# One window of distance bias per token, and a memory projection in plain float32, in an eight-core encoder layer

## The chip, the cores and the metric

The kernel is one layer of a streaming encoder, run on all eight cores of one Trainium2 chip. The sequence of 512 tokens is cut into eight parts of 64; each core computes its own part of the output and exchanges nothing with the others. The metric is the device time of the slowest core, in microseconds (us).

## The reference, cut to what matters

```python
mh = rms_norm(mem, norm_mem[l])
mkv = jnp.einsum("bmd,de->bme", mh, w_mem_kv[l])      # mem: 256 tokens x 1024
mk, mv = jnp.split(mkv, 2, axis=-1)                   # 256 x 512 each
mk = rms_norm(mk.reshape(bsz, MEM_LEN, MEM_HEADS, MEM_HD), mk_norm[l])
...
rel = (kj - (WIN_CHUNKS - 1) * CHUNK) - qi            # distance of key and query
bias = rel_bias.astype(jnp.float32)[t5_buckets(rel)]  # a number per head and distance
scores = jnp.where(valid[None, :, None, None, None, :], scores + bias, NEG_INF)
```

Around these stand a gated convolution branch, a sliding-window attention with eight heads, the cross-attention over the 256 memory tokens, three sigmoid gates, the merge, an output projection, and a feed-forward part with its own convolution. All weights are float32.

## The kernel before

All five engines run programs written out by hand that meet at semaphores. Weights arrive in **pieces** of 128 rows x 2048 numbers (1 MB, four blocks of 512 columns), on one queue that SyncE issues in a fixed order: q (four half pieces), kv, mk (2), mv (2), mq (2), conv (6), gate (12), branch, wo, up, down. They land in a ring of seven `stage` slots; SyncE issues a load once the piece seven places earlier has let its slot go (`load`, L393).

A piece meets its activations on TensorE in one of two ways. A **whole** piece (`whole`, L188: q, kv, a few of up and down) is read from `stage` as plain float32, one matmul for each block of 512 columns; its slot is free when TensorE is done with it. Any other piece is **split**: ScalarE rounds it into `w_hi` (L734), VectorE writes the remainder `w_lo` (L984), and TensorE runs three matmuls in float32r (`matmul3`, L469, lines L470 to L472): high by high, high by low, low by high. Its slot is free when VectorE has made `w_lo`. `w_hi` and `w_lo` have four slots, freed by TensorE.

The memory tokens are treated likewise. TensorE turns them (L507), VectorE multiplies by the gain (`take_gained`, L1001), ScalarE makes `mem_hi` (L748) and VectorE `mem_lo` (L1012), for four blocks of 512 columns. `project_memory` (L519) then handles the two mk pieces and the two mv pieces, each with two groups of 128 memory tokens by four blocks: 24 matmuls for a piece.

The table of distance biases is eight rows of 257 numbers. TensorE makes it (`relvec`, L540), VectorE copies it out (L1057), ScalarE's queue stores it in DRAM (L779) and loads it back as `rel_flip` (L792): for each of 66 tokens and each of eight heads one stretch of 192 numbers, shifted by one number from token to token. VectorE adds the mask to it (L1095) and later the scores (L1105).

VectorE's program is one line of work. Behind L1095 stand in it: the split of mq's first piece, the eight additions of scores (L1105), the maximum (L1114), the split of mq's second piece, the squares of mk's heads (L1022, L1023), and, after a root on GpSimd (L920), the two products that make `mk_n` (L1029). TensorE turns `mk_n` (the eight transposes at L590, recorded at L507) between the mq projection and the first conv piece, and nothing behind it in its program can start earlier.

Of the kernel before, what the change touches and what calls it, by code (L numbers as in the profile page):

```python
# [17 lines left out]
P = 128  # L18
CORES = 8
SEQ, D, MEM = 512, 1024, 256  # L20
KD = D // P
HD, NH, NKV, MH, MHD = 64, 8, 2, 4, 128
# [12 lines left out]
T = OWN + HALO  # L35
TK = 3 * CHUNK
Q0 = TK - T
TC, C0 = T + HALO, Q0 - HALO
TILES = ((0, P), (P, TK))
REL = TK + T - 1  # L40
QB = 4

KV = NKV * HD
KP, COLS = KD // 2, 512
# [5 lines left out]
GAIN_SLOTS = 3  # L50
# [137 lines left out]
def whole(piece):  # L188

    return (piece[0] in ("q", "kv") or (piece[0] == "up" and piece[1] % 2 and piece[-1])  # L190
            or (piece[0] == "down" and DOWN[piece[-1]][0][0] >= WHOLE_ROWS))
# [13 lines left out]
def trunk(nc, x_in, mem_in, tables_in, rows_in, rel_in, w_q, w_kv, w_mk, w_mq, w_mv, w_conv, w_gate,  # L205
          w_branch, w_o, w_up, w_down, out):
    f32, f32r = mybir.dt.float32, mybir.dt.float32r
    ALU, ACT, AX = mybir.AluOpType, mybir.ActivationFunctionType, mybir.AxisListType
# [3 lines left out]
    with ctx:  # L212
        def sb(name, shape, dt=f32):
            return ctx.enter_context(nc.sbuf_tensor(name, shape, dt))

        def sem(name):
            return ctx.enter_context(nc.semaphore(name))
# [57 lines left out]
        squared = cut(COLS)  # L275
        with nc.sbuf_tensor("mem_hi", [P, KD, MEM], f32r) as mem_hi, nc.sbuf_tensor("mem_lo", [P, KD, MEM], f32r) as mem_lo:
            pass
        sig, merged, merge_tmp = sb("sig", [P, 3 * KD, T]), sb("merged", [P, KD, T]), sb("merge_tmp", [P, QB, T])
        y_parts = sb("y_parts", [P, D])
        sb("rest_of_mem_hi_lo", [P, 2 * KD * MEM - (4 * KD + QB) * T - 2 * COLS])  # L280

# [7 lines left out]
        bias, probs = cut(NH, TK, parts=T, back=attention_width - QB * TC - 2 * QB * T - 2 * NH * TK), cut(NH, TK, parts=T)  # L289
        rel_flip = probs  # L290
        junk = cut(D, back=attention_width - QB * TC - 2 * QB * T - NH * TK)
        rel_row = cut(REL, parts=NH, back=attention_width - QB * TC - 2 * QB * T - 2 * NH * TK)
        rel_sb = cut(NH + REL, parts=BUCKETS)
        gain_slots = [mv_t[:, 0, :], mv_t[:, 1, :], cut(COLS, back=attention_width - QB * TC - 2 * QB * T)]
        cut(0, back=attention_width - QB * TC - 2 * QB * T)
# [34 lines left out]
        for n in range(4):  # L330
            at_b, at_t = slice(n % 2 * QB, (n % 2 + 1) * QB), slice(n // 2 * P, (n // 2 + 1) * P)
            slot = gain_slots[n % GAIN_SLOTS].rearrange("p (a c) -> p a c", c=P)
            GAINED.append(("gain_mem", slot, mem_hi[:, at_b, at_t], mem_lo[:, at_b, at_t], at_b))
        for n in range(2):
# [14 lines left out]
        own_hi_ready, own_split = sem("own_hi_ready"), sem("own_split")  # L349
        gain_hi, gain_split = sem("gain_hi"), sem("gain_split")  # L350
        squares, mean_ready, root_ready = sem("squares"), sem("mean_ready"), sem("root_ready")
# [11 lines left out]
        def wait_taken(engine, name):  # L363

            engine.wait_ge(taken[BANK[name]], NTH[name])
# [77 lines left out]
        def _(pe):  # L443
# [13 lines left out]
            def split_piece(piece):  # L457

                s = SPLITS.index(piece)
                pe.wait_ge(lo_dve, s + 1)  # L460
                return w_hi[:, s % SPLIT_SLOTS, :], w_lo[:, s % SPLIT_SLOTS, :]
# [7 lines left out]
            def matmul3(dst, x_hi, x_lo, hi, lo, first, last):  # L469
                nc.tensor.matmul(dst, x_hi, hi, start=first, stop=False)  # L470
                nc.tensor.matmul(dst, x_hi, lo, start=False, stop=False)  # L471
                return nc.tensor.matmul(dst, x_lo, hi, start=False, stop=last)  # L472
# [46 lines left out]
            def project_memory(name, part, ps):  # L519

                hi, lo = split_piece((name, "piece", part))
                for t in range(2):
                    at_t = slice(t * P, (t + 1) * P)
                    for k in range(KP):
                        kk, at_k = part * KP + k, slice(k * COLS, (k + 1) * COLS)
                        last = matmul3(ps[t][:, :], mem_hi[:, kk, at_t], mem_lo[:, kk, at_t], hi[:, at_k], lo[:, at_k],
                                       kk == 0, kk == KD - 1)
                signal((name, "piece", part), last)
# [30 lines left out]

            pe.wait_ge(gain_split, 4)  # L560
            ps = [bank_for(("mk", t)) for t in range(2)]
# [111 lines left out]

            pe.wait_ge(gain_split, 5)
            project(("up", 0), m_hi, m_lo, parts=(0,))
            turn_x2(1)
            project(("up", 1), m_hi, m_lo, parts=(0,))
            pe.wait_ge(gain_split, 6)
            project(("up", 0), m_hi, m_lo, parts=(1,))
# [41 lines left out]
        def _(act_):  # L721
# [23 lines left out]

            def take_gained_hi(n):
                wait_taken(act_, ("gain", n))
                nc.scalar.activation(GAINED[n][2], GAINED[n][1], ACT.Copy).then_inc(gain_hi, 1)  # L748

            def take(name, dst, src, scale=1.0):  # L750
# [32 lines left out]

            for n in MEM_INPUTS:
                take_gained_hi(n)
            for t in range(2):
# [4 lines left out]
            act_.wait_ge(squares, 4)  # L791
            act_.dma_start(rel_flip, bass.AP(tensor=rel_dram.tensor, offset=0, ap=[[1, T], [REL, NH], [1, TK]]))\  # L792
                .then_inc(relflip_in, 16)
# [175 lines left out]
        def _(dve):  # L969
# [3 lines left out]
            def then(ins):  # L973

                chain[0] += 1
                ins.then_inc(dve_chain, 1)
                dve.wait_ge(dve_chain, chain[0])
# [15 lines left out]
            def take_gained(n):  # L993

                gain, dst, _, _, at_b = GAINED[n]
                _, count, width = dst.shape
                if n == MEM_INPUTS[GAIN_SLOTS]:
                    dve.wait_ge(gain_split, 1)
                dve.wait_ge(pe_done, DONE[("gain", n)])
                a = PARAM_AT[gain]  # L1000
                nc.vector.tensor_tensor(dst, blocks(("gain", n), width, count),  # L1001
                                        params[:, a + at_b.start:a + at_b.stop].unsqueeze(2).broadcast_to([P, count, width]),
                                        ALU.mult).then_inc(taken[BANK[("gain", n)]], 1)

            def take_gained_lo(n):

                if n not in MEM_INPUTS:
                    wait_taken(dve, ("gain", n))
                    then(nc.vector.tensor_copy(GAINED[n][2], GAINED[n][1]))
                else:  # L1010
                    dve.wait_ge(gain_hi, n - len(X_INPUTS) + 1)
                nc.vector.tensor_tensor(GAINED[n][3], GAINED[n][1], GAINED[n][2].bitcast(f32), ALU.subtract)\  # L1012
                    .then_inc(gain_split, 1)
# [49 lines left out]

            for n in MEM_INPUTS[:3]:
                take_gained(n)
            take_gained_lo(MEM_INPUTS[0])
            take_gained(MEM_INPUTS[3])
            for n in MEM_INPUTS[1:]:
                take_gained_lo(n)
            r = RAWS.index(("raw", ("q",))) % TOK_SLOTS  # L1070
# [340 lines left out]
```

## Time and profile before

| | |
|---|---|
| median of the two timed runs | 289.73 us (289.29 and 290.17) |
| the profiled execution | 288.78 us |
| its span on the slowest core (core 0) | 286.8 us |
| spans of the eight cores | 285.0 to 286.8 us |
| TensorE busy, core 0 | 261.0 us (91%) |
| VectorE busy | 212.6 us (74%) |
| ScalarE busy | 164.4 us (57%) |
| bytes moved | 76.41 MB, 266 GB/s over the span |

The span runs from the first to the last instruction of a core. A matmul's record lasts longer than the distance to the next one, since matmuls overlap in the array, so costs of matmuls are read from the distance of their starts. A plain float32 matmul leaves two records, a float32r one leaves one. The granted clock is the share of TensorE's 2.4 GHz that it was given: 0.50 is the 1.2 GHz level, 1.00 is 2.4 GHz, and 0.81 is a value between that this trace shows from about 80 to 243 us. An engine that is idle off the path costs nothing.

### The profile page before, as it was taken

How to read it: one execution, taken by the hardware profiler on the slowest of the kernel's cores; microseconds unless marked ns; L12 is line 12 of the kernel's file. 1: busy time of each engine (PE TensorE's matmuls, PEld its weight loads, DVE VectorE, ACT ScalarE, POOL GpSimd, SP SyncE). 2: the span in 40 equal slices, each digit the busy share in tenths (PEclk: the TensorE clock that was granted, in tenths of full speed). 3: DMA queues.
4: the chain of work that ended last, by engine and by line, in shares of the span. 5: the costliest groups of instructions: out<-in, count | busy, mean ns of one | idle time of the engine just before them, and what ended most of it. 6: DMA issues, size and time to landing. Idle time of an engine off the chain costs nothing.

```text
span 286.8 us, 3026 instructions; the slowest of 8 cores (285.0 to 286.8 us)
## 1 busy us (share of the span) xinstructions
PE 261.0 (91%) x1076; PEld 157.2 (55%) x1076; DVE 212.6 (74%) x294; ACT 164.4 (57%) x203; POOL 32.3 (11%) x45
## 2 busy tenths in 40 slices
PE   0699799973799999999999999999999999996894
PEld 0337577851566466756666665546464646474552
DVE  0318880697999977777759998886878787999932
ACT  2407854039567838576657787374656565788310
POOL 0000510006042000000000000101121111125100
PEclk9999899999598888888888888888888888999999
DMA  6999999844299877979997798829797969899901
GB/s 132 255 347 324 335 338 344 315 166 147 58 358 314 295 287 263 311 218 302 316 328 234 291 329 295 275 81 323 267 310 278 324 260 329 308 332 255 359 13 37
DMA packets 12470, 76.41 MB, mean 266 GB/s; under 512 B 1390, under 2 KB 2408, under 8 KB 4008
## 3 DMA queue, kind: packets, MB, share of 16 engines
q1 hardware_dynamic: 11632, 75.50, 78.9%
q10 hardware_dynamic: 824, 0.72, 1.0%
q8 instruction: 8, 0.13, 0.2%
q14 instruction: 6, 0.05, 0.0%
HBM read 75.95 MB, written 0.27 MB: 266 GB/s over the span
## 4 chain that ended last, share of the span: by engine, by line
PE 66%; DVE 16%; DMA 12%; issue 2%; ACT 2%; POOL 1%; SPq 0%; ACTq 0%; DVEq 0%
PE bank L470 16%; PE bank L472 16%; PE bank L471 16%; PE bank L483 10%; DMA attention<-distance_bias_dram 8%; DVE w_lo L984 7%; DMA stage<-w_q_dram 4%; PE bank L507 3%; PE bank L698 2%; DVE up_t L1273 2%; DVE inputs L1029 1%; PE bank L621 1%; DVE attention L1105 1%; ACT attention L744 1%; DVE attention L1001 1%
## 5 line engine op out<-in xcount | busy, mean ns | idle before, releaser
L984 DVE TENSOR_TENSOR w_lo<-stage,w_hi 128x2048 fp32r<-128x2048 f32 (+1 forms) x62 | 138.0, 2250 | 8.1 <-ACT w_hi L734 7.9
L734 ACT ACTIVATE w_hi<-stage 128x2048 fp32r<-128x2048 f32 (+1 forms) x62 | 114.8, 1868 | 14.1 <-PE bank L472 9.6
L470 PE MATMUL bank<-w_hi,h_hi 128*66 128x512 f32 (+1 forms) x180 | 80.3, 446 | 1.9 <-DVE w_lo L984 1.9
L472 PE MATMUL bank<-w_hi,h_lo 128*66 128x512 f32 (+1 forms) x180 | 77.3, 429 | 0.0
L471 PE MATMUL bank<-w_lo,h_hi 128*66 128x512 f32 (+1 forms) x180 | 77.2, 429 | 0.0
L470 PEld LDWEIGHTS bank<-w_hi,h_hi 128*66 128x66 f32 (+1 forms) x180 | 27.7, 154 | 20.9 <-issue 3.0
L472 PEld LDWEIGHTS bank<-w_hi,h_lo 128*66 128x66 f32 (+1 forms) x180 | 27.6, 153 | 19.2 <-issue 0.4
L471 PEld LDWEIGHTS bank<-w_lo,h_hi 128*66 128x66 f32 (+1 forms) x180 | 27.7, 154 | 16.9 <-issue 1.6
L483 PE MATMUL bank<-stage,h_f 128*66 128x512 f32 x56 | 30.8, 701 | 1.6 <-DMA stage<-w_q_dram 1.6
L752 ACT ACTIVATE tok<-bank,stat 66x512 f32<-66x512 f32 x14 | 9.6, 683 | 39.3 <-PE bank L472 20.1
L920 POOL TENSOR_TENSOR stat<-stat,neg_half 128x2 f32<-128x2 f32 (+3 forms) x7 | 11.0, 1583 | 161.2 <-DVE stat L1017 161.2
L1273 DVE SCALAR_TENSOR_TENSOR up_t<-bank,params,up_t 128x64 f32<-128x64 f32 x88 | 18.9, 277 | 0.7
L706 PE MATMUL bank<-w_hi,act_pair 128*128 128x512 f32 x38 | 15.7, 412 | 3.6 <-DVE w_lo L984 3.5
L483 PEld LDWEIGHTS bank<-stage,h_f 128*66 128x66 f32 x56 | 8.5, 162 | 18.1 <-issue 17.2
L507 PEld LDWEIGHTS bank<-params,tok 66*128 66x128 f32 (+1 forms) x108 | 11.7, 152 | 6.4 <-issue 1.1
L1264 DVE TENSOR_SCALAR up_t<-bank,params 128x64 f32<-128x64 f32 x22 | 6.5, 338 | 11.5 <-ACT up_t L882 11.4
L707 PE MATMUL bank<-w_lo,act_pair 128*128 128x512 f32 x38 | 15.0, 395 | 0.0
L470 PE MATMUL bank<-w_hi,mem_hi 128*128 128x512 f32 x32 | 13.4, 420 | 1.6 <-DVE w_lo L984 1.6
L949 POOL TENSOR_TENSOR act<-up_t 128x128 f32<-128x128 f32 x11 | 6.9, 631 | 70.7 <-ACT up_t L889 70.7
L471 PE MATMUL bank<-w_lo,mem_hi 128*128 128x512 f32 x32 | 13.3, 417 | 0.0
L472 PE MATMUL bank<-w_hi,mem_lo 128*128 128x512 f32 x32 | 13.3, 415 | 0.0
L507 PE MATMUL bank<-params,tok 66*128 66x66 f32 (+1 forms) x108 | 11.9, 239 | 0.0
(127 smaller groups left out, 224.6 us busy)
## 6 DMA issues: line engine op xcount, KB each, us to landing
stage<-w_up_dram SPq DMA_DIRECT2D x22, 1024.0 KB, 7.5
stage<-w_gate_dram SPq DMA_DIRECT2D x12, 1024.0 KB, 7.3
stage<-w_down_dram SPq DMA_DIRECT2D x8, 1024.0 KB, 11.3
stage<-w_conv_dram SPq DMA_DIRECT2D x6, 1024.0 KB, 17.3
stage<-w_branch_dram SPq DMA_DIRECT2D x6, 1024.0 KB, 6.4
stage<-w_o_dram SPq DMA_DIRECT2D x4, 1024.0 KB, 6.7
stage<-w_down_dram SPq DMA_DIRECT2D x5, 512.0 KB, 9.5
stage<-w_q_dram SPq DMA_DIRECT2D x4, 512.0 KB, 11.7
```

Of the source, the lines that this page charges most:

```text
L470: nc.tensor.matmul(dst, x_hi, hi, start=first, stop=False)
L471: nc.tensor.matmul(dst, x_hi, lo, start=False, stop=False)
L472: return nc.tensor.matmul(dst, x_lo, hi, start=False, stop=last)
L483: last = nc.tensor.matmul(ps[0:x_f.shape[2], :], x_f[:, kk, :], w[:, k * COLS:(k + 1) * COLS], start=(kk == 0), stop=(kk == of * count - 1))
L507: last = nc.tensor.transpose(ps[0:width, c * rows_:(c + 1) * rows_], src, ident[0:rows_, 0:rows_])
L706: nc.tensor.matmul(down[half][:, :], act_pair[:, b, :], hi[:, at_k], start=(b == 0), stop=False)
L707: last = nc.tensor.matmul(down[half][:, :], act_pair[:, b, :], lo[:, at_k], start=False, stop=False)
L734: nc.scalar.activation(w_hi[:, s % SPLIT_SLOTS, 0:WIDTH[PIECES[n]]], staged(n), ACT.Copy).then_inc(hi_ready, 1)
L752: nc.scalar.activation(dst, src, ACT.Copy, scale=scale).then_inc(taken[BANK[name]], 1)
L920: nc.gpsimd.tensor_tensor(s, s, neg_half[:, 0:s.shape[1]], ALU.pow).then_inc(root_ready, 1)
L984: nc.vector.tensor_tensor(w_lo[:, s % SPLIT_SLOTS, part], staged(PIECES.index(SPLITS[s])), w_hi[:, s % SPLIT_SLOTS, part].bitcast(f32), AL ...
L1273: ins = nc.vector.scalar_tensor_tensor(out=t, in0=blocks(("up", i), T)[:, c, tap:tap + OWN], scalar=param("ffn_taps", tap * 2 * FB + featu ...
```

## The change

`whole` takes the mk and mv pieces in, so they are not split, and `project_memory` runs one plain float32 matmul where three float32r ones stood. `mem_hi` and `mem_lo` give way to one float32 tensor `mem_f`, into which `take_gained` writes at once; ScalarE's copies and VectorE's remainders for it are gone. The load of the distance table becomes one stretch of 1991 numbers per token (`FLIP`: seven rows of 257 and 192 more), which holds the same windows; VectorE's addition reads them at a stride of 257.

```diff
-    return (piece[0] in ("q", "kv") or (piece[0] == "up" and piece[1] % 2 and piece[-1])
+    return (piece[0] in ("q", "kv", "mk", "mv") or (piece[0] == "up" and piece[1] % 2 and piece[-1])
...
-        with nc.sbuf_tensor("mem_hi", [P, KD, MEM], f32r) as mem_hi, nc.sbuf_tensor("mem_lo", [P, KD, MEM], f32r) as mem_lo:
+        with nc.sbuf_tensor("mem_f", [P, KD, MEM], f32) as mem_f:
...
-        rel_flip = probs
+        FLIP = (NH - 1) * REL + TK
+        rel_flip = cut(NH, REL, parts=T, back=attention_width - QB * TC - 2 * QB * T - NH * TK)
+        rel_window = attention[0:T, attention_width - QB * TC - 2 * QB * T - NH * TK:][:, 0:FLIP]
...
-            GAINED.append(("gain_mem", slot, mem_hi[:, at_b, at_t], mem_lo[:, at_b, at_t], at_b))
+            GAINED.append(("gain_mem", mem_f[:, at_b, at_t], None, None, at_b))
...
-                hi, lo = split_piece((name, "piece", part))
+                w = whole_piece((name, "piece", part))
...
-                        last = matmul3(ps[t][:, :], mem_hi[:, kk, at_t], mem_lo[:, kk, at_t], hi[:, at_k], lo[:, at_k],
-                                       kk == 0, kk == KD - 1)
+                        kk = part * KP + k
+                        last = nc.tensor.matmul(ps[t][:, :], mem_f[:, kk, t * P:(t + 1) * P], w[:, k * COLS:(k + 1) * COLS],
+                                                start=(kk == 0), stop=(kk == KD - 1))
...
-            pe.wait_ge(gain_split, 4)
+            for n in MEM_INPUTS:
+                wait_taken(pe, ("gain", n))
...
-            for n in MEM_INPUTS:
-                take_gained_hi(n)
+            act_.wait_ge(mem_loaded, 16)
...
-            act_.dma_start(rel_flip, bass.AP(tensor=rel_dram.tensor, offset=0, ap=[[1, T], [REL, NH], [1, TK]]))\
+            act_.dma_start(rel_window, bass.AP(tensor=rel_dram.tensor, offset=0, ap=[[1, T], [1, FLIP]]))\
...
-            for n in MEM_INPUTS[:3]:
+            for n in MEM_INPUTS:
                 take_gained(n)
-            take_gained_lo(MEM_INPUTS[0])
-            take_gained(MEM_INPUTS[3])
-            for n in MEM_INPUTS[1:]:
-                take_gained_lo(n)
```

How the order of instructions changes is shown at three places (line numbers differ by a few between the two kernels).

TensorE, from the turn of q to the second mk piece, before; three lines repeat for each block:

```order
L507 MATMUL bank<-params,tok 128x66 x3
L470 MATMUL bank<-w_hi,mem_hi 128x512 [waits taken4,lo_dve,taken3,gain_split]
L471 MATMUL bank<-w_lo,mem_hi 128x512
L472 MATMUL bank<-w_hi,mem_lo 128x512
...
L566 MATMUL bank<-params,attention 128x128 [waits taken5,k_normed]
L566 MATMUL bank<-params,attention 128x64
L470 MATMUL bank<-w_hi,mem_hi 128x512 [waits lo_dve]
```

The same place with the change:

```order
L506 MATMUL bank<-params,tok 128x66 x3
L524 MATMUL bank<-stage,mem_f 128x512 [waits taken3,taken0,taken4,taken7,w_loaded5,taken6,taken5]
L524 MATMUL bank<-stage,mem_f 128x512 x7
L565 MATMUL bank<-params,attention 128x128 [waits taken5,k_normed]
L565 MATMUL bank<-params,attention 128x64
L524 MATMUL bank<-stage,mem_f 128x512 [waits w_loaded6]
```

24 matmuls of a piece became eight, and the wait is for the loaded piece (`w_loaded`) and the four gained blocks (`taken`), no longer for VectorE's remainders (`lo_dve`, `gain_split`).

VectorE, from the mean of k's heads to mq's first split, before:

```order
L1017 TENSOR_SCALAR stat<-stat 128x4 [waits dve_chain]
L1035 TENSOR_SCALAR attention<-bank,params 128x264 [waits pe_done]
L984 TENSOR_TENSOR w_lo<-stage,w_hi 128x2048 [waits hi_ready]
L1029 TENSOR_TENSOR attention<-attention,stat 128x128 [waits root_ready]
L1029 TENSOR_TENSOR attention<-attention,stat 64x128
L984 TENSOR_TENSOR w_lo<-stage,w_hi 128x2048 [waits hi_ready]
L1035 TENSOR_SCALAR attention<-bank,params 128x192 [waits pe_done]
L1095 TENSOR_TENSOR attention<-attention,rows 66x8x66 [waits rows_loaded,relflip_in]
L1095 TENSOR_TENSOR attention<-attention,rows 66x8x2
L1095 TENSOR_TENSOR attention<-attention,rows 66x8x124
L984 TENSOR_TENSOR w_lo<-stage,w_hi 128x2048 [waits hi_ready,dve_chain]
```

The same place with the change:

```order
L1007 TENSOR_SCALAR stat<-stat 128x4 [waits dve_chain]
L1025 TENSOR_SCALAR attention<-bank,params 128x264 [waits pe_done]
L1019 TENSOR_TENSOR attention<-attention,stat 128x128 [waits root_ready]
L1019 TENSOR_TENSOR attention<-attention,stat 64x128
L1025 TENSOR_SCALAR attention<-bank,params 128x192 [waits pe_done]
L1081 TENSOR_TENSOR attention<-attention,rows 66x8x66 [waits rows_loaded,relflip_in]
L1081 TENSOR_TENSOR attention<-attention,rows 66x8x2
L1081 TENSOR_TENSOR attention<-attention,rows 66x8x124
L979 TENSOR_TENSOR w_lo<-stage,w_hi 128x2048 [waits hi_ready,dve_chain]
```

The two mv splits are gone from here, the two mk splits from just ahead of it; the order of the rest is kept.

SyncE, the loads of mv to gate, before and (from the fourth row) with the change:

```order
L402 DMA stage<-w_mq_dram 128x2048 [waits pe_done] x2
L402 DMA stage<-w_conv_dram 128x2048 [waits pe_done]
L402 DMA stage<-w_conv_dram 128x2048 [waits lo_dve] x5
...
L401 DMA stage<-w_mq_dram 128x2048 [waits pe_done] x2
L401 DMA stage<-w_conv_dram 128x2048 [waits pe_done] x5
L401 DMA stage<-w_conv_dram 128x2048 [waits lo_dve]
```

Four of the conv loads now wait until TensorE has finished with the mk and mv pieces, where VectorE's split let them go.

## Rows read from the trace of the kernel before

**Rows 1.** Chain that ended last, 22 to 78 us: start, length, what

```profile
28.79 23.93 DMA attention<-distance_bias_dram
...
54.67 2.29 DVE w_lo L984
...
68.97 3.83 DVE inputs L1029 x2
```

**Rows 2.** Waits, 24 to 76 us: engine, line, releaser, us in total, times, longest

```profile
DVE attention L1095 <- DMA attention<-distance_bias_dram: 10.8, 1, 10.8
...
PE bank L470 <- DVE w_lo L984: 1.6, 1, 1.6
...
PE bank L507 <- DVE inputs L1029: 5.6, 1, 5.6
```

**Rows 3.** Windows of core 0: stretch, us, engines' busy us, clock, DMA share, GB/s

```profile
36.00:53.00 17.00, 17.00 (x79) 13.21 (x78) 6.13 (x9) 6.91 (x5) 1.01 (x1) 0.98 1.00 342
62.00:77.00 15.00, 7.57 (x29) 4.40 (x28) 13.38 (x13) 13.32 (x25) 4.35 (x2) 0.79 0.23 73
77.00:115.00 38.00, 38.00 (x179) 22.93 (x177) 33.94 (x42) 24.12 (x30) 4.88 (x2) 0.84 0.87 298
```

**Rows 4.** TensorE's timeline, core 0: start, us, line, operation, tiles, records

```profile
30.87 0.46 PE L507 MATMUL bank<-params,tok 66*128 66x66 f32 x4
40.19 0.47 PE L566 MATMUL bank<-params,attention 128*128 128x128 f32 x2
46.36 2.22 PE L577 MATMUL bank<-attention 64*66 64x192 f32 x16
48.51 0.50 PE L470 MATMUL bank<-w_hi,mem_hi 128*128 128x512 f32 x1
59.81 0.40 PE L470 MATMUL bank<-w_hi,h_hi 128*66 128x512 f32 x1
72.85 1.97 PE L507 MATMUL bank<-params,inputs 128*128 128x128 f32 x8 [5.57 <-DVE inputs L1029]
84.84 2.27 PE L603 MATMUL bank<-attention 128*66 128x256 f32 x8
276.00 5.31 PE L698 MATMUL bank<-stage,act 128*128 128x512 f32 x12
```

**Rows 5.** The chain once more: a split block, a whole up piece, both at 0.81

```profile
183.41 0.26 PE bank L470
186.56 4.20 PE bank L483 x8
```

**Rows 6.** TensorE's timeline on core 3: kv, turn of q, first mscore

```profile
24.60 8.95 PE L554 MATMUL bank<-stage,h_f 128*128 128x256 f32 x32 [2.17 <-DMA stage<-w_kv_dram]
33.48 0.46 PE L507 MATMUL bank<-params,tok 66*128 66x66 f32 x4
...
83.83 0.43 PE L603 MATMUL bank<-attention 128*66 128x256 f32 x1
```

**Rows 7.** Spans of the cores

```profile
core 0: 286.8 us, clock 0.877
...
core 3: 285.7 us, clock 0.875
```

**Rows 8.** Timeline of ScalarE: mem's squares, table load, mv's second split

```profile
26.39 1.04 ACT L744 ACTIVATE attention<-inputs 128x1024 f32<-128x1024 f32 x1
28.79 0.31 ACTq L792 DMA_DIRECT2D attention<-distance_bias_dram  x1
37.01 1.92 ACT L734 ACTIVATE w_hi<-stage 128x2048 fp32r<-128x2048 f32 x1 [2.18 <-DMA stage<-w_mv_dram]
```

**Rows 9.** Windows of TensorE's clock, core 0: stretch, us, busy, clock, DMA

```profile
74.00:76.00 2.00, 1.68 (x6) 0.50 0.00 0
...
84.00:85.00 1.00, 1.00 (x6) 0.96 1.07 442
...
243.00:244.00 1.00, 1.00 (x8) 0.87 1.21 328
```

More of the change, by code:

```diff
@@ L279, in trunk @@
         y_parts = sb("y_parts", [P, D])
-        sb("rest_of_mem_hi_lo", [P, 2 * KD * MEM - (4 * KD + QB) * T - 2 * COLS])
         attention_width = TK + QB * T + 4 * KV + 2 * COLS + 2 * NH * TK + QB * TC + 2 * QB * T
@@ L293, in trunk @@
         rel_sb = cut(NH + REL, parts=BUCKETS)
-        gain_slots = [mv_t[:, 0, :], mv_t[:, 1, :], cut(COLS, back=attention_width - QB * TC - 2 * QB * T)]
         cut(0, back=attention_width - QB * TC - 2 * QB * T)
@@ L331, in trunk @@
             at_b, at_t = slice(n % 2 * QB, (n % 2 + 1) * QB), slice(n // 2 * P, (n // 2 + 1) * P)
-            slot = gain_slots[n % GAIN_SLOTS].rearrange("p (a c) -> p a c", c=P)
-            GAINED.append(("gain_mem", slot, mem_hi[:, at_b, at_t], mem_lo[:, at_b, at_t], at_b))
+            GAINED.append(("gain_mem", mem_f[:, at_b, at_t], None, None, at_b))
         for n in range(2):
@@ L349, in trunk @@
         own_hi_ready, own_split = sem("own_hi_ready"), sem("own_split")
-        gain_hi, gain_split = sem("gain_hi"), sem("gain_split")
+        gain_split = sem("gain_split")
         squares, mean_ready, root_ready = sem("squares"), sem("mean_ready"), sem("root_ready")
@@ L519, in project_memory @@
             def project_memory(name, part, ps):
-                hi, lo = split_piece((name, "piece", part))
+                w = whole_piece((name, "piece", part))
                 for t in range(2):
-                    at_t = slice(t * P, (t + 1) * P)
                     for k in range(KP):
-                        kk, at_k = part * KP + k, slice(k * COLS, (k + 1) * COLS)
-                        last = matmul3(ps[t][:, :], mem_hi[:, kk, at_t], mem_lo[:, kk, at_t], hi[:, at_k], lo[:, at_k],
-                                       kk == 0, kk == KD - 1)
+                        kk = part * KP + k
+                        last = nc.tensor.matmul(ps[t][:, :], mem_f[:, kk, t * P:(t + 1) * P], w[:, k * COLS:(k + 1) * COLS],
+                                                start=(kk == 0), stop=(kk == KD - 1))
                 signal((name, "piece", part), last)
@@ L671, in _ @@
             project(("wo", 1), m_hi, m_lo, parts=(1,), halfway=lambda: turn_x2(0))
-            pe.wait_ge(gain_split, 5)
+            pe.wait_ge(gain_split, 1)
             project(("up", 0), m_hi, m_lo, parts=(0,))
@@ L677, in _ @@
             project(("up", 1), m_hi, m_lo, parts=(0,))
-            pe.wait_ge(gain_split, 6)
+            pe.wait_ge(gain_split, 2)
             project(("up", 0), m_hi, m_lo, parts=(1,))
@@ L744, in square @@
                 nc.scalar.activation(out, src, ACT.Square, accum_out=total).then_inc(squares, 1)
-            def take_gained_hi(n):
-                wait_taken(act_, ("gain", n))
-                nc.scalar.activation(GAINED[n][2], GAINED[n][1], ACT.Copy).then_inc(gain_hi, 1)
             def take(name, dst, src, scale=1.0):
@@ L996, in take_gained @@
                 _, count, width = dst.shape
-                if n == MEM_INPUTS[GAIN_SLOTS]:
-                    dve.wait_ge(gain_split, 1)
                 dve.wait_ge(pe_done, DONE[("gain", n)])
@@ L1005, in take_gained_lo @@
             def take_gained_lo(n):
[L1007 to L1011, printed above, removed]
+                wait_taken(dve, ("gain", n))
+                then(nc.vector.tensor_copy(GAINED[n][2], GAINED[n][1]))
                 nc.vector.tensor_tensor(GAINED[n][3], GAINED[n][1], GAINED[n][2].bitcast(f32), ALU.subtract)\
```

## The prediction

> **What bounds the kernel now.** I first read the busy shares and the windows. TensorE is busy 91% of the span; from 77 us on it never rests (38.00 of 38.00 us in the stretch to 115, with VectorE at 33.9 and the DMA engines at 0.87), while between 62 and 77 it works 7.6 of 15 us and the weights hardly flow (73 GB/s against 342 in the stretch 36 to 53) [rows 3]. So the kernel is bound by TensorE's sum of work, plus one hole. The list of waits names the hole: TensorE waits 5.6 us for L1029, the product that makes `mk_n`, and VectorE had waited 10.8 us for the distance table [rows 2]. The chain ties the two together: the table's load takes 23.93 us, from 28.79 to 52.72, and behind it VectorE goes through the bias, both mq splits, the scores and the squares until `mk_n` is done at 72.8 [rows 1], when TensorE's turns start [rows 4]. From the table's landing to the end of `mk_n` is 72.8 - 52.7 = 20.1 us, without a long gap. The hole also costs clock: at 74 to 76 us the granted clock is 0.50, the 1.2 GHz level, after the engine had idled [rows 9].
>
> **The matmuls.** A split block on 128 memory tokens takes three matmuls. From the first mv matmul at 48.51 to the first mq one at 59.81 are 48 of them, so 11.30 / 48 = 0.235 us each and 0.71 us for three [rows 4]. A plain float32 one of the same size is at L698: twelve records, two for each matmul, in 5.31 us. The last record outlasts its distance to the next by 0.16, so (5.31 - 0.16) / 6 = 0.86 us [rows 4]. The change thus adds 0.15 us to each of 32 blocks, 4.9 us of TensorE's time. This part alone makes the bounding engine slower.
>
> The Trainium skill (FP8 and Floating Point Precision, TensorE Precision Notes) says that true float32 takes four passes through the array. By that, estimated, the ratio of one plain matmul to the three would be 4 to 3, or 1.33; the rows give 0.86 / 0.71 = 1.21. The rows decide, and by the page's ratio the addition would be 7.5 us.
>
> **The other engines.** ScalarE loses four splits of about 1.9 us, VectorE four of 2.3 us, and the four copies and four remainders of the memory go. All that lies beside TensorE's work, but for one wait: the 1.6 us ahead of the first mk matmul [rows 2] was for `w_lo`, and the piece and the gained blocks are there by then.
>
> **The table.** ScalarE runs mem's squares at 26.39 and issues the load at 28.79 [rows 8], behind the copies of the memory. Without them the squares start when q is taken at about 23, so the load goes out near 25.4. Its cost is unknown, and I bound it from both sides. In packets: 528 stretches took 23.93 us [rows 1] beside a full stream of 8 KB weight rows; 66 stretches at that price per stretch are 3.0 us. In bytes: it is 66 x 1991 x 4 = 526 KB where it was 406 KB, so 31.0 us. I take 3 to 8 us, nearer the packets, because 406 KB in 24 us is a twentieth of the 342 GB/s that flow in that time, so it was not bytes that held it. A landing by 34 us is ahead of L1095's turn, which VectorE reaches behind kT at about 39.
>
> **When `mk_n` comes.** VectorE does the bias 39 to 41 and the first mq split by 45 (mv's second piece landed at 37.0 [rows 8]; mq's follow at 3 us a piece). The scores' matmuls end at 47.6 by the sum below, VectorE's additions at 49, its maximum at 51.6, the second split at 54, the squares at 57, the root at 58.6, `mk_n` at 62.4. All are durations as they stand in the 20.1 us.
>
> **TensorE's sum on core 0.** From the turn of q at 30.87: the turn 0.3, four pieces of 8 x 0.86 = 27.5, kT 0.4, the scores 2.15 (46.36 to 48.51), mq 24 x 0.235 = 5.65: 36.0 us, so the turns of `mk_n` could start at 66.9, with 4.5 us to spare, where they start at 72.85. From there to the first mscore matmul are 12.0 us (72.85 to 84.84) [rows 4], some 4.8 of them at the low clock, which I count at 2.2 too long; without a hole they take 9.8. So mscore stands at 76.7, **8.1 us earlier**.
>
> **The slowest core.** The time is that of the slowest core, and core 3 shows why the gain is smaller. It waited 2.17 us for kv and then ran kv in 8.95 us, so its turn of q starts at 33.48; before, the hole swallowed that, and its mscore at 83.83 was no later than elsewhere [rows 6]. With no hole it comes at 33.48 + 36.0 + 9.8 = 79.3, 4.5 us earlier, and its span of 285.7 [rows 7] becomes 281.2, against 278.7 for core 0. The slowest core falls from 286.8 by 5.6 us if a kv wait of that size is there again, by about 7.4 if not. I take 6.5. The profiled execution at 288.78 would become 282.3; the median shown is 0.95 above it, hence **283.2 us**.
>
> **What is moved in SyncE's queue.** Four conv loads wait for TensorE's end with mk and mv. By the sum those ends are 38, 45, 54 and 61 us; the fourth and fifth conv loads leave then, and all that stands behind them in the queue, the sixth and gate, from 61.3 on at 3 us each. Their splits are due from 67 us, their matmuls from 76: 8 us or more in hand. I cost this at nothing, covered by that lead.
>
> **The rivals.**
> *The table still lands late, by its bytes.* Issued at 25.4 and 31.0 us long, it lands at 56.4, `mk_n` ends at 76.5, and the hole opens wider: 3.7 us later than now. 288.78 + 3.7 and the 0.95 give 293.4: slower than before. It decides from a landing at 46.8 on (66.9 - 20.1), and turns the gain into a loss from 52.7 on. Against it speaks the rate above. Chance 0.08.
> *The clock falls earlier.* The granted clock falls to 0.81 at 85 us on core 0, after the hole, and is back to 1.00 at 244 [rows 9]. With no hole TensorE works on without rest from 31, and plain float32 suffers most: four blocks of an up piece take 4.20 us at 0.81, 1.05 each, against 0.86; a split matmul takes 0.26 against 0.235 [rows 5]. If the fall comes at the start of mv (47.6) and its end stays, that is 16 x 0.19 + 60 x 0.03 = 4.8 us back: 288.0; if its end moves with it, about 285. Chance 0.15. This case's trace speaks against it by the 30 us of dense work before the hole at full clock.
> The Trainium skill (TensorE: Matmul & The Clock Gate, Seeing it yourself) has a limiter that takes a die to 13/16 within about 5 to 20 us of dense matmuls on a third core and holds it while the load lasts. By that rule the fall belongs in the float32 stretch and the result to this rival; the trace shows the 0.81, but not at that time after the first dense work.
> *The clock falls later or not at all.* Each split matmul past 77 us would gain 0.03 of 0.26, up to 18 us in 158; VectorE, near 0.89 of the stretch to 115, would take the bound at some 12. 270 to 279, chance 0.05.
> *A weight piece is late.* The conv loads that now wait for TensorE cost 2 to 3 us at 76 us: 285.5. The lead of 8 us speaks against. Chance 0.08.
>
> **How the numbers follow.** The forecast has 0.64, with its own range 280.5 to 285.5. About 2% (283.9) is what a measurement here tells from no change, and it cuts through my case: I put 0.44 of the 0.64 below it. With 0.05 and a little of the early clock (0.03) that is 0.52 for faster, 0.04 for slower (the wide end of the late table, 295.5), 0.44 between. For 8 in 10 the range reaches into the early clock and the late piece and leaves out the late table and the lasting full clock: 279.5 to 288.5.
>
> **What would show it.** Right: no wait of VectorE on the table, or under 2 us; TensorE without a wait for L1029 and at full clock from 31 to 80; mk and mv blocks 0.86 us apart; mscore at 75 to 79 on all cores, with spans that now differ with their kv waits. Wrong: a landing past 47 us, 0.81 ahead of 67 us, ScalarE waiting on `w_conv`, or a later stretch that gives the lead back.

## The result, and the profile after

The changed kernel takes **263.86 us** (median of 11 executions, 263.21 to 264.76). The kernel before, beside it on the same chip, took 289.68 (10 executions, 288.61 to 293.16). The ratio is 0.911, with a 95% interval of 0.909 to 0.913. The forecast was 283.2 with a range from 279.5 to 288.5, so the gain is four times the one forecast.

For all counts below: in some executions, called *fallen* here, the granted clock of TensorE falls to 0.81 for some 160 us on two, four, six or all cores; the fallen cores then have a mean granted clock of 0.81 to 0.93 (most 0.87 to 0.89), and all cores of an unfallen execution have 0.97 or more.

The page of the changed kernel, slowest core: span, busy times (share, instructions), the clock in 40 slices, the packets, and the queue that carries the distance table.

```profile
span 261.9 us, 2943 instructions; the slowest of 8 cores (259.8 to 261.9 us)
...
PE 243.4 (93%) x1044; PEld 138.3 (53%) x1044; DVE 200.9 (77%) x286; ACT 154.8 (59%) x195; POOL 30.9 (12%) x45
...
PEclk9999999999999999999999999999999999999999
...
DMA packets 12008, 76.53 MB, mean 292 GB/s; under 512 B 1390, under 2 KB 1880, under 8 KB 3546
...
q10 hardware_dynamic: 362, 0.84, 1.2%
```

The table's queue has 462 packets less, which is 528 stretches less 66. The clock row is the surprise: no slice is under nine tenths of full speed, where 23 of the 40 slices before were at eight tenths. The spans by core, which answer to [rows 7], say the same of all eight:

```profile
core 0: 259.8 us, clock 0.998
...
core 2: 261.9 us, clock 1.000
...
core 3: 260.5 us, clock 0.999
```

Windows of core 2, which answer to [rows 3] (stretch, us, busy us of TensorE, its weight loads, VectorE, ScalarE and GpSimd with their counts, granted clock, DMA share, GB/s):

```profile
36.00:53.00 17.00, 17.00 (x53) 8.01 (x52) 10.89 (x18) 6.38 (x11) 0.00 (x0) 1.00 0.81 297
62.00:77.00 15.00, 15.00 (x74) 9.40 (x73) 13.90 (x11) 12.02 (x10) 2.98 (x1) 1.00 0.88 269
77.00:115.00 38.00, 38.00 (x204) 23.56 (x203) 34.34 (x39) 28.16 (x40) 1.90 (x1) 1.00 1.00 333
115.00:184.00 69.00, 66.77 (x314) 38.44 (x313) 60.19 (x69) 49.81 (x53) 2.01 (x5) 1.00 0.92 316
184.00:247.00 63.00, 59.48 (x253) 34.88 (x252) 59.48 (x109) 43.69 (x54) 14.71 (x28) 1.00 0.99 334
```

The hole is gone (15.00 of 15.00 us busy between 62 and 77), and from 115 us on TensorE has short rests, 3.7 us of them in five waits for VectorE's splits: VectorE, at 59.48 of the last 63.00, begins to share the bound. TensorE's timeline on core 2, which answers to [rows 4] (start, us, line, operation, tiles, records):

```profile
30.79 0.47 PE L506 MATMUL bank<-params,tok 66*128 66x66 f32 x4
31.09 7.08 PE L524 MATMUL bank<-stage,mem_f 128*128 128x512 f32 x16
38.01 0.48 PE L565 MATMUL bank<-params,attention 128*128 128x128 f32 x2
38.42 7.13 PE L524 MATMUL bank<-stage,mem_f 128*128 128x512 f32 x16
45.48 2.22 PE L576 MATMUL bank<-attention 64*66 64x192 f32 x16
47.63 14.00 PE L524 MATMUL bank<-stage,mem_f 128*128 128x512 f32 x32
61.07 0.79 PE L469 MATMUL bank<-w_hi,h_hi 128*66 128x512 f32 x1
...
67.07 1.04 PE L506 MATMUL bank<-params,inputs 128*128 128x128 f32 x8
76.48 1.89 PE L602 MATMUL bank<-attention 128*66 128x256 f32 x8
```

From the turn of q to the turns of `mk_n` are 67.07 - 30.79 = 36.3 us, without one wait. The first mscore matmul stands at 76.48; before it stood at 84.84 on the slowest core. From there to the end of the span are 261.9 - 76.48 = **185.4 us**, where they were 286.8 - 84.84 = **202.0**. So of the 24.9 us between the two spans, 8.4 lie ahead of mscore and 16.5 behind it, where the change moved nothing: there only the clock differs.

The other two engines, core 2. First ScalarE's table load and its first mq split ([rows 8] before), then VectorE's mask on the table, its maximum and its two products for `mk_n`:

```profile
25.15 0.30 ACTq L787 DMA_DIRECT2D attention<-distance_bias_dram  x1
...
41.49 1.91 ACT L733 ACTIVATE w_hi<-stage 128x2048 fp32r<-128x2048 f32 x1 [9.76 <-DMA stage<-w_mq_dram]
```

```profile
38.86 1.88 DVE L1081 TENSOR_TENSOR attention<-attention,rows 66x528 f32<-66x528 f32 x3
...
51.39 0.16 DVE L1103 TENSOR_TENSOR stat<-rows,stat 66x8 f32<-66x8 f32 x1
...
58.48 3.83 DVE L1019 TENSOR_TENSOR inputs<-inputs,stat 128x512 f32<-128x512 f32 x2 [1.45 <-POOL stat L915]
```

VectorE's row on the table has no bracket: it waited for nothing. `mk_n` is done at 58.48 + 3.83 = 62.3, 4.8 us ahead of its turn.

### The profile page after: what moved, and what is told of

It reads as the page before. It is cut to its first block, busy times and chain, and to the rows that moved or that the text cites. A ratio compares the mean times of both kernels' runs of the same rounds, so it can differ in the third digit from the quotient of the medians.

```text
span 261.9 us, 2943 instructions; the slowest of 8 cores (259.8 to 261.9 us)
## 1 busy us (share of the span) xinstructions
PE 243.4 (93%) x1044; PEld 138.3 (53%) x1044; DVE 200.9 (77%) x286; ACT 154.8 (59%) x195; POOL 30.9 (12%) x45
## 4 chain that ended last, share of the span: by engine, by line
PE 68%; DVE 19%; issue 6%; DMA 4%; ACT 2%; SPq 0%; ACTq 0%
PE bank L469 12%; PE bank L471 12%; PE bank L470 12%; DVE w_lo L979 11%; PE bank L524 11%; PE bank L482 9%; PE bank L506 4%; DMA stage<-w_q_dram 4%; PE bank L552 3%; DVE up_t L1259 3%; PE bank L697 2%; ACT w_hi L733 1%; PE bank L620 1%; DVE up_t L1250 1%; PE bank L576 1%
## 5 line engine op out<-in xcount | busy, mean ns | idle before, releaser
L979 DVE TENSOR_TENSOR w_lo<-stage,w_hi 128x2048 fp32r<-128x2048 f32 (+1 forms) x58 | 128.9, 2244 | 8.0 <-ACT w_hi L733 7.8
L733 ACT ACTIVATE w_hi<-stage 128x2048 fp32r<-128x2048 f32 (+1 forms) x58 | 107.3, 1868 | 18.2 <-DMA stage<-w_mq_dram 9.8
L469 PE MATMUL bank<-w_hi,h_hi 128*66 128x512 f32 (+1 forms) x180 | 74.1, 412 | 1.6 <-DVE h_lo L1210 1.3
L471 PE MATMUL bank<-w_hi,h_lo 128*66 128x512 f32 (+1 forms) x180 | 70.9, 394 | 0.0
L470 PE MATMUL bank<-w_lo,h_hi 128*66 128x512 f32 (+1 forms) x180 | 70.9, 394 | 0.0
L471 PEld LDWEIGHTS bank<-w_hi,h_lo 128*66 128x66 f32 (+1 forms) x180 | 24.6, 137 | 17.1
L470 PEld LDWEIGHTS bank<-w_lo,h_hi 128*66 128x66 f32 (+1 forms) x180 | 24.7, 137 | 15.3 <-issue 1.5
L524 PE MATMUL bank<-stage,mem_f 128*128 128x512 f32 x64 | 28.2, 596 | 0.0
L524 PEld LDWEIGHTS bank<-stage,mem_f 128*128 128x128 f32 x64 | 11.9, 190 | 14.2 <-issue 14.1
L944 POOL TENSOR_TENSOR act<-up_t 128x128 f32<-128x128 f32 x11 | 7.4, 671 | 62.4 <-ACT up_t L884 62.4
L506 PEld LDWEIGHTS bank<-params,tok 66*128 66x128 f32 (+1 forms) x108 | 10.9, 142 | 5.6 <-issue 1.0
L705 PEld LDWEIGHTS bank<-w_hi,act_pair 128*128 128x128 f32 x38 | 7.1, 188 | 8.1 <-issue 6.8
```

The lines of the kernel that those rows point to most:

```text
L506: last = nc.tensor.transpose(ps[0:width, c * rows_:(c + 1) * rows_], src, ident[0:rows_, 0:rows_])
L524: last = nc.tensor.matmul(ps[t][:, :], mem_f[:, kk, t * P:(t + 1) * P], w[:, k * COLS:(k + 1) * COLS], start=(kk == 0), stop=(kk == KD - 1))
L705: nc.tensor.matmul(down[half][:, :], act_pair[:, b, :], hi[:, at_k], start=(b == 0), stop=False)
L733: nc.scalar.activation(w_hi[:, s % SPLIT_SLOTS, 0:WIDTH[PIECES[n]]], staged(n), ACT.Copy).then_inc(hi_ready, 1)
L979: nc.vector.tensor_tensor(w_lo[:, s % SPLIT_SLOTS, part], staged(PIECES.index(SPLITS[s])), w_hi[:, s % SPLIT_SLOTS, part].bitcast(f32), AL ...
```

## The experiments

### The two halves apart

Each half of the change was run by itself. The first keeps all splits and changes the table's load alone. Since `rel_window` lies under other buffers, it waits for the memory's splits:

```diff
-            act_.dma_start(rel_flip, bass.AP(... ap=[[1, T], [REL, NH], [1, TK]]))
+            act_.wait_ge(gain_split, 3)
+            act_.dma_start(rel_window, bass.AP(... ap=[[1, T], [1, FLIP]]))
```

> Only the load of the distance table is changed (one stretch per token); mk and mv stay split in float32r. Two theories on why the granted clock no longer falls to 0.81. THE HOLE: the fall follows TensorE's rest of about 6 us and its restart on all cores, so whatever takes the hole away keeps the clock. THE KIND: the 96 float32r matmuls on 128 memory tokens are what brings the fall, and plain float32 avoids it. The hole: clock near 1.00 all along, time 258 to 263 us (the changed kernel's 263.9 less up to 4.9 us, as the split blocks take 0.71 us where plain ones take 0.86). The kind: fall at about 80 us as before, 282 to 284 us (289.7 less the hole of 6 to 7 us).

Measured: 262.91 (262.48 to 263.13), ratio 0.908 (0.905 to 0.911). It was run again beside the whole change on two more chips.

> The changed kernel once more, on one chip with the next three and with the kernel before. Three theories now. THE REST: the fall of the clock to 0.81 follows a rest of TensorE of several us. THE KIND: float32r work on 128 memory tokens raises the chance of a fall, plain float32 does not. THE CHIP: how easily the clock falls differs between chips, so only kernels of one chip can be compared. All three: no fall here, 263 to 265 us.

> The window load alone, mk and mv split in float32r, no rest. The rest: no execution with a fallen pair of cores, 262 to 264 us. The kind: falls in some or most executions, median 276 to 280 us if in more than half. On a chip where the clock hardly falls both give 262 to 264 us.

> The changed kernel on one more chip. Both the rest and the kind: no or hardly any falls, 263 to 265 us, whatever the chip does with the kernel before.

> The window alone, mk and mv in float32r, no rest. If the kernel before falls beside it in nearly all executions (as on chips 0 and 5): no falls, 262 to 264 us. If it falls in a quarter to a half of them (as on 6 and 15) and the kind matters there: falls in a third or more, 276 to 280 us in those. If only the rest counts: no falls on any chip.

On chip 0 the window alone took 263.07 (262.31 to 263.82) and the whole change 263.87 (263.34 to 264.12); on chip 8 it was 263.43 (262.43 to 264.49) and 263.58 (263.19 to 264.46). The load alone does all that the change does; the float32 half brings nothing that can be measured, and by the medians costs 0.8 us at most. Why it doesn't cost the 4.9 us of added matmuls is seen in TensorE's timeline of the window alone, core 1. These are its rests between 30 and 78 us (brackets: idle time before the row, and what ended it), with the turns of `mk_n`:

```profile
31.97 0.47 PE L472 MATMUL bank<-w_hi,mem_hi 128*128 128x512 f32 x1 [0.88 <-DVE w_lo L987]
...
38.60 0.53 PE L568 MATMUL bank<-params,attention 128*128 128x128 f32 x2 [0.82 <-DVE attention L1032]
...
63.85 1.04 PE L509 MATMUL bank<-params,inputs 128*128 128x128 f32 x8
66.02 0.42 PE L472 MATMUL bank<-w_hi,h_hi 128*68 128x512 f32 x1 [1.13 <-DVE w_lo L987]
...
75.11 1.94 PE L605 MATMUL bank<-attention 128*66 128x256 f32 x8 [0.35 <-DVE attention L1038]
```

The changed kernel has no such rest on that core. Its turns of `mk_n` stand at 66.68 there, 2.8 us later, but its mscore at 76.09, only 1.0 later; behind mscore both need 185.4 us (260.5 - 75.11 and 261.5 - 76.09). So plain float32 adds 4.9 us of matmuls and takes away waits for VectorE: the change pays with one engine what it saves on another.

The second half alone: the changed kernel with the old load of 528 stretches.

```diff
-            act_.dma_start(rel_window, bass.AP(... ap=[[1, T], [1, FLIP]]))
+            act_.dma_start(rel_flip[:, :, 0:TK], bass.AP(... ap=[[1, T], [REL, NH], [1, TK]]))
```

> Only mk and mv are changed to plain float32; the table is loaded in 528 stretches as before, but issued at about 25 us. Landing at 25.2 + 23.9 = 49 us, mk_n ready at 69 us, TensorE there at 65 to 67 us: a short hole of 2 to 4 us. The kind: no fall, 266 to 268 us. The hole: undecided by size; if a short hole is enough the fall is back and the time is 284 to 287 us, if not 266 to 268 us. A fall here would speak against the kind.

Measured: 269.75, with four of five executions at 269.3 to 269.9 and one fallen at 284.32; ratio 0.931 (0.928 to 0.934). VectorE waits 10.9 us for the table again, and TensorE rests 2.7 us ahead of `mk_n`. A window of its core 5:

```profile
70.00:74.00 4.00, 3.28 (x12) 2.02 (x11) 4.00 (x3) 2.49 (x2) 0.00 (x0) 0.51 1.01 330
```

Even this rest of 2.7 us, which ends at 69.6, is followed by some 7 us at half clock (0.50 from 74 to 76 too), yet in four executions of five the clock doesn't go to 0.81. So it is not the late table as such that costs 16 us, and the rest became the suspect.

### The rest of TensorE, filled and put back

The kernel before, with 24 matmuls of no use ahead of the wait for `mk_n`; they write into a bank that is overwritten:

```diff
+            spare = bank_for(("mkT", 0))
+            for n in range(24):
+                nc.tensor.matmul(spare[0:T, :], own_hi[:, n % KD, :], mem_hi[:, n % 4 * 2:n % 4 * 2 + 2, :], ...)
             pe.wait_ge(mk_normed, 2)
```

> The kernel before with 24 further float32r matmuls (66 x 512, into a bank that is free then, their results overwritten) just ahead of the wait for mk_n: TensorE works through the 5.6 us in which it waited; everything else, the late table included, stays. The hole: no fall, 268 to 272 us (289.7 less 18 us for 158 us at full clock and 2 us for the warm restart). The kind: fall as before, 287 to 290 us.

> The kernel before with the rest filled by 24 matmuls, mk and mv in float32r. The rest: no falls, 271 to 273 us, however often the kernel before falls beside it. The kind: falls about as often as in the kernel before, 271 to 290 us.

Measured: 271.59 (271.08 to 272.88), ratio 0.939 (0.933 to 0.944), and 271.95 (271.15 to 272.88) on chip 0. **Useless work makes the kernel 17 us faster.** TensorE's timeline of core 1 shows a first rest that stays (3.18 us, for mq's second split), the filling, and the first mscore:

```profile
64.35 0.45 PE L470 MATMUL bank<-w_hi,h_hi 128*66 128x512 f32 x1 [3.18 <-DVE w_lo L987]
...
68.46 5.95 PE L590 MATMUL bank<-mem_hi,h_hi 128*66 128x512 f32 x24
...
84.30 1.94 PE L606 MATMUL bank<-attention 128*66 128x256 f32 x8 [0.35 <-DVE attention L1038]
```

mscore is as late as before, and the span of this core is 269.8: behind mscore it takes 185.5 us, where the changed kernel takes 185.4, with the program of the kernel before. First the long stretch in the kernel before (core 0), then the hole and the long stretch in this one (core 1); columns as in [rows 3]:

```profile
85.00:240.00 155.00, 155.00 (x653) 89.54 (x652) 126.15 (x166) 98.33 (x119) 9.99 (x21) 0.81 0.84 283
```

```profile
62.00:77.00 15.00, 12.65 (x52) 7.67 (x53) 13.38 (x13) 12.96 (x25) 4.35 (x2) 0.89 0.20 74
...
85.00:240.00 155.00, 152.67 (x724) 89.05 (x723) 140.24 (x198) 112.39 (x139) 14.43 (x30) 1.00 0.94 316
```

At 1.00 the stretch holds 724 matmul records in place of 653. The weights still hardly flow between 62 and 77 us (74 GB/s, 73 before), so it was not the transfers' restart that brought the fall.

The other way round: the changed kernel with a rest put back at the same place, by five slow operations of GpSimd that TensorE waits for.

```diff
+            pool.wait_ge(pe_done, DONE[("mq", "piece", 1)])
+            for n in range(5):
+                ins = nc.gpsimd.tensor_tensor(idle[...], ident[:, 0:NH], ident[:, 0:NH], ALU.pow)
+            ins.then_inc(rested, 1)
...
+            pe.wait_ge(rested, 1)
             pe.wait_ge(mk_normed, 2)
```

> The changed kernel with a rest of TensorE put back ahead of the turns of mk_n: it waits for five short operations on GpSimd that start when the mq projection ends, 5 to 8 us. The hole: the fall to 0.81 is back within 15 us of the restart, 284 to 290 us. The kind: no fall, 270 to 273 us (263.9 and the rest itself, with a slow restart).

Measured: 276.44 in one execution and 292.2 to 292.9 in three, which are fallen (7 of 16 pairs of cores). The list of waits, core 5:

```profile
PE bank L508 <- POOL idle L930: 10.0, 1, 10.0
```

The unfallen 276.44 is the rest's direct price, 12.6 us over the change's 263.86: ten of rest, and 2.6 that I put down to the half clock behind it. The other 16 come with the fall. Weights flowed all through this rest. On this chip (5) and with it on chips 0 and 8, the kernel before fell in 27 of 29 executions, and the kernels whose longest rest in their traces, behind the start, is at most 3.4 us (the change, the window alone, the float32 half alone, the filled ones, the hybrid below) in one of 49, which is that of the float32 half. On chip 5 the fall thus goes with the long rest ahead of the turns of `mk_n` in both directions, and on chip 0 it goes when the rest is filled. On chip 8 neither was run; there the kernels without the rest differ from the one before in more than the rest.

### Other chips, other counts

The next question was how long a rest must be, and whether its place matters. The same edit with three operations and with one, and three ahead of the fourth gate block, at 118 us:

> The changed kernel with a rest of TensorE of about 6 us ahead of the turns of mk_n (three operations of about 2 us on GpSimd), the length that the kernel before had there. If the rest and the restart bring the fall, several cores of each execution show a mean clock of 0.87 to 0.89 and spans 15 to 18 us above the others, and the median is 284 to 290 us. If the fall needs something else of the kernel before, all cores stay at 0.98 or more and the time is 271 to 273 us.

> The same with one operation, a rest of about 2 us. If any gap brings the fall: 282 to 286 us. If only a rest does that is long enough to take the granted clock to 0.50 ahead of the restart: 265.5 to 267 us, all cores at 0.99 or more.

> The changed kernel with the rest of 6 us moved to the fourth gate column block, at about 115 us, in the middle of float32r work on 66 tokens. If a rest brings the fall wherever it stands, the clock falls on several cores from about 125 us on and the median is 280 to 288 us. If what matters is the place behind the memory projection, no fall and 270 to 273 us.

And, to get the best of both halves, the window alone with only mk's first piece in plain float32, which covers the first split's wait (the gained memory is kept once more in float32 for it, under the last slot of `w_lo`, which VectorE leaves alone until TensorE is done):

```diff
-    return (piece[0] in ("q", "kv") or
+    return (piece[0] in ("q", "kv") or piece == ("mk", "piece", 0) or
```

> One stretch per token, and plain float32 for mk's first piece alone: it needs no split and can start at once; the other three pieces stay split and take 0.71 us a block instead of 0.86. No hole, so no fall. TensorE's sum: 3 x 8 x 0.15 = 3.7 us less than the changed kernel, 1.6 to 2 us less than with the window alone (no wait for the first split, no slow restart behind it): 260 to 261.5 us. If instead a later wait takes these back, 262.5 to 264 us.

These four ran on chip 15, where even the kernel before fell in only 11 of 23 executions. Measured: rest of 6.8 us, 273.60, none of 10 fallen; rest of 3.6 us, 270.07, one of 5; rest of 8.4 us at the gate, 275.45, one of 10. The hybrid fell in **7 of 8** (276.9 to 287.1, and 264.12 once), without a long rest: behind the start no core of its trace rests longer than 3.0 us. Its cores 1 and 2 in one execution, and windows of core 1:

```profile
core 1: 274.7 us, clock 0.888
core 2: 261.3 us, clock 0.998
```

```profile
40.00:43.00 3.00, 3.00 (x14) 2.46 (x13) 2.27 (x2) 2.44 (x2) 0.00 (x0) 0.99 1.01 333
43.00:44.00 1.00, 1.00 (x5) 0.82 (x4) 1.00 (x5) 0.18 (x1) 0.00 (x0) 0.81 1.00 344
...
202.00:203.00 1.00, 1.00 (x5) 0.61 (x4) 1.00 (x1) 0.00 (x0) 0.00 (x0) 0.83 1.10 352
203.00:204.00 1.00, 1.00 (x6) 0.54 (x4) 0.48 (x1) 0.00 (x0) 0.00 (x0) 1.00 0.96 311
```

Here the clock falls at 43 us, ahead of the scores, in the middle of busy work (3.00 of 3.00 us ahead of it), and comes back at 203, also in busy work. A rest does stand shortly ahead, but a short one: 1.2 us on this core, which ends at 38.3, and 0.9 on core 0, which fell with it. Cores 3, 4 and 7 rest 2.1, 2.5 and 3.0 us at the same place and don't fall. So my theory that only a long rest brings the fall is false.

On chip 0 the same hybrid did not fall:

> mk's first piece plain, three pieces in float32r, no rest; it fell in seven of eight executions on another chip than the first four kernels. The rest: no falls, 260.5 to 262 us. The kind: falls as often as with the window alone. A fall much more often than there would point to the change of kind from one matmul to the next.

Measured: 265.45 (262.35 to 266.94), none of 6 fallen, and no better than the change at 263.87. No kernel here is reliably ahead of the window alone.

A last set was to separate rest from float32r: rests in the changed kernel, and the kernel before filled by half (12 matmuls in place of 24).

> The changed kernel with a rest of about 6 us ahead of the turns of mk_n, once more beside the kernel before, in the hope of a chip on which that one falls often. The rest alone: falls about as often as the kernel before, 286 to 290 us in those executions. If the rest needs the idle DMA queues and the state of the kernel before as well: no falls, 273 to 275 us.

> The same rest at the fourth gate block, at about 115 us. The rest alone, wherever it stands: falls as often as in the run before this one, 286 to 291 us. The place matters: 274 to 276 us without falls.

> The kernel before with 12 matmuls in the rest instead of 24, so that about 2.8 us of it stay. If only a rest counts that takes the granted clock to 0.50: no falls, 271 to 273 us, as with 24. If any rest of some us does: falls in a part of the executions, 286 to 290 us in those.

> The changed kernel with a rest of 10 us, which fell in 3 of 4 executions on a chip on which the kernel before fell in all 7. The rest alone: again falls about as often as the kernel before, 292 to 293 us in those executions, 276 to 277 us in the others.

This was chip 6; the kernel before fell in 6 of 23. Measured: 273.29 with the rest of 6.8 us (one of 12 fallen), 274.72 with the one at the gate (none of 6), 276.49 with 10.0 us (one of 5), and 282.14 for the half filled one, **8 of 15** fallen; its seven others are at 272.8 to 274.9. One stretch of it in one execution, cores 2 and 4:

```profile
78.00:80.00 2.00, 2.00 (x9) 1.25 (x8) 1.93 (x4) 1.64 (x1) 0.00 (x0) 0.81 1.04 410
```

```profile
78.00:80.00 2.00, 2.00 (x10) 1.18 (x9) 1.93 (x5) 1.41 (x1) 0.33 (x1) 1.00 0.85 319
```

The same work at the same moment has 0.81 on one core and 1.00 on the other. The rest that the half filling leaves ahead of the turns of `mk_n` is 2.7 us on core 2 and 1.2 on core 4, but cores 0, 1, 5 and 7 rest 2.8 us there and don't fall. Nor did that rest bring this fall, which came ahead of it, while core 2 was busy with the filling; windows, and the turns with the rest before them:

```profile
67.00:68.00 1.00, 1.00 (x6) 0.57 (x4) 0.47 (x1) 1.00 (x2) 1.00 (x2) 0.92 1.03 434
68.00:69.00 1.00, 0.75 (x3) 0.16 (x1) 1.00 (x1) 1.00 (x1) 1.00 (x1) 0.81 0.14 57
```

```profile
71.42 1.77 PE L507 MATMUL bank<-params,inputs 128*128 128x128 f32 x8 [2.67 <-DVE inputs L1032]
```

Together:

| executions fallen | kernel before | no rest over 3.4 us | of these, float32r in mk and mv (in the hybrid in all but one piece) | plain mk and mv, a rest put in |
|---|---|---|---|---|
| chips 0, 5, 8 | 27 of 29 | 1 of 49 | 0 of 32 | 3 of 4 (10 us) |
| chips 6, 15 | 17 of 46 | 15 of 23 | 15 of 23 | 4 of 48 (3.6 to 10 us) |

The one of 49 is of the float32 half alone on chip 5, with its own rest of up to 2.8 us. On chips 6 and 15 plain float32 goes with few falls even with rests up to 10 us, and float32r with many, with short rests alone. What a fall there hangs on is **open**; so are, on the other chips, the least length of a rest that brings it, and the role of its place. The change itself and the window alone were never tried on such a chip: the last set that was to do so came onto chip 8, which is of the first kind.

## Why the prediction was wrong

**The stage: right.** The load goes out at 25.15 (forecast 25.4), and VectorE at 38.86 doesn't wait for it. So it landed within 13.7 us, far from the 31.0 of the rival by bytes; the 3 to 8 us themselves no row shows. The maximum ends at 51.4 (forecast 51.6) and `mk_n` at 62.3 (62.4).

**The matmuls: right.** The first eight plain matmuls take 38.01 - 31.09 = 6.92 us, 0.87 apiece (forecast 0.86), and the sum from the turn of q to the turns of `mk_n` is 36.3 us on core 2 and 64.90 - 28.68 = 36.2 on core 0 (forecast 36.0). What I missed beside it: without these 4.9 us VectorE's waits come up, so that the window alone is ahead by only 1.0 us at mscore.

**The queue of SyncE: right.** TensorE had no wait for weights between 30 and 78 us, and ScalarE none for a conv piece.

**The slowest core: near.** mscore came at 76.48 where 76.7 was forecast for a core with that turn of q, and the first mscore of the other seven is at 74.3 to 76.1. The long wait for kv on one core [rows 6] didn't come back, so the 5.6 to 7.4 us forecast for the slowest core were 8.4.

**The step that failed: the clock behind the hole.** The sum took the stretch from mscore to the end as it was, 0.81 from 85 to 243 us [rows 9], and only shifted it. The right term stood in the rival that the clock falls later or not at all, with "up to 18 us in 158" and 270 to 279 as its result, and I gave it 0.05. It measured 16.5 us. The filled kernel shows that the clock alone is behind it: 185.5 us from mscore on with the old program and no fall. Even that rival was sized too small: VectorE didn't take the bound at 12 us, though it comes close (the tail of the chain of the changed kernel, start, us, what):

```profile
219.29 4.40 DVE w_lo L979 x2
...
225.99 4.40 DVE w_lo L979 x2
...
232.68 2.99 DVE w_lo L979 x2
```

What misled me is the argument from 30 us of dense work at full clock ahead of the hole. It was not quite so: behind the rest of 1.64 us ahead of the first mk matmul, core 0 had 0.50 from 34 to 36 us. I used it against an earlier fall, which indeed did not come in the changed kernel, and did not ask why the fall came only *after* the hole, 9 to 15 us behind the start of the turns of `mk_n`. On the chips where the hole was filled or put back, the rest was what set those matmuls apart. The rule of the Trainium skill that I weighed (TensorE: Matmul & The Clock Gate, Seeing it yourself) has the fall come in the first dense work, and hold while the load lasts. In the changed kernel 230 us of dense work on eight cores passed without a fall in 23 executions of 23, and where the clock did fall it came back under load, at 203, 227 and 243 us. The measurements decide.

**What the 25.8 us are.** On chips 0 and 8 one execution each of the kernel before did not fall: 274.13 and 273.3, where the medians beside them are 288.97 and 289.04. Some 15 us of the gain are thus the clock, and some 10 the stage (the change took 263.87 and 263.58 there). A fallen execution shows the same within itself: in the first one on chip 8 cores 0 and 1 fell and took 286.7 and 285.1 us, and the six others took 267.5 to 270.8 with the same program. Of the stage's 10 us 8.4 are seen at mscore, and the rest fits the closer spacing of the cores (unfallen cores 267.7 to 272.2 before, 259.8 to 261.9 after), which I haven't tested by itself.

## What to carry to other kernels

Where a granted clock below full speed stands behind a hole, price the hole twice: its own length, and all that runs slower behind it. Test this with a cheap edit, by filling the hole with useless matmuls; if the time falls, removing the hole is worth more than its idle time. Count the executions in which the clock falls, by pair of cores and by chip, before you compare medians: on two of the five chips where I counted (6 and 15), the same kernel before was unfallen in more than half of its executions, with medians of these of 272.6 and 274.0 us against 281.7 and 283.0 for the fallen ones.

## What the hardware showed that I had not expected

- The fall to 0.81 comes to pairs of cores: 0 and 1, 2 and 3, 4 and 5, 6 and 7. In the 75 executions of the kernel before that stood beside the experiments, 79 of 300 pairs fell, and never one core of a pair without the other. One more pair, at 0.949 and 0.955 in a fallen execution, is not counted.
- In all three traces that hold a fall it lasts nearly the same time, 158 to 163 us, wherever it begins: 85 to 243 us on cores 0 and 1 of the kernel before and 81 to 242 or 244 on the others, 43 to 203 in the hybrid, 67.6 to 226.9 in the half filled kernel (with half clock from 72 to 75). It begins and ends with TensorE busy.
- A fall costs a core of the kernel before some 17 us on chips 0, 5 and 8 (median span 286 against 269) and some 11 on chips 6 and 15 (280 against 269). No trace holds a fall of that kernel on the latter two; in the half filled one on chip 6 it began ahead of the rest, so that part of it ran over idle time.
- A rest of 2.7 us is followed by some 7 us at half clock (float32 half alone, core 5). From the turns of `mk_n` to the first mscore matmul that core takes 82.76 - 69.63 = 13.1 us where the changed kernel takes 9.4, so it costs more than its own length again, 0.7 us of a further wait included.
- 66 stretches of 7.9 KB landed within 13.7 us beside the full stream of weights; 528 of 768 bytes took 23.93 [rows 1], though they are fewer bytes.
